# A transformer kernel on one core: latent queries turned by DMA transposes instead of TensorE, latent keys scaled once with both norm weights, dilated keys joined in place

### What is the reference?

```python
def hybrid_layer(x, norm_g, w_in, ...):
    h = rmsnorm(x, norm_g)
    proj = h @ w_in
    (a_b, a_c, a_x, a_z, c_q, c_kv, k_pe, b_z, dq, dk, dv, c_z, gate_pre) = jnp.split(proj, SPLIT_POINTS, axis=-1)
    ...
    q = (rmsnorm(c_q, q_a_norm_g) @ w_uq).reshape(B, S, MLA_HEADS, MLA_QK)
    kv = (rmsnorm(c_kv, kv_a_norm_g) @ w_ukv).reshape(B, S, MLA_HEADS, MLA_NOPE + MLA_V)
    k_nope, v = jnp.split(kv, [MLA_NOPE], axis=-1)
    k = jnp.concatenate([k_nope, jnp.broadcast_to(k_pe[:, :, None, :], (B, S, MLA_HEADS, MLA_ROPE))], axis=-1)
    q = rmsnorm(q, mla_q_norm_g)
    k = rmsnorm(k, mla_k_norm_g)
    q = jnp.concatenate([q[..., :MLA_NOPE], apply_rope_2(q[..., MLA_NOPE:], cos, sin)], axis=-1)
    k = jnp.concatenate([k[..., :MLA_NOPE], apply_rope_2(k[..., MLA_NOPE:], cos, sin)], axis=-1)
    o_b = causal_block_attention(q.transpose(0, 2, 1, 3), k.transpose(0, 2, 1, 3), v.transpose(0, 2, 1, 3),
                                 MLA_QK ** -0.5)
    ...
    dq = rmsnorm(dq.reshape(B, S, DIL_GROUPS, DIL_HEADS, DIL_HEAD_DIM), dil_q_norm_g[:, None, :])
    dk = rmsnorm(dk.reshape(B, S, DIL_GROUPS, DIL_HEADS, DIL_HEAD_DIM), dil_k_norm_g[:, None, :])
    # for each of 3 groups: dilated_group_attention(dq, dk, dv, ...), merged by log-sum-exp
    ...
    merged = g_a * (y_a @ w_out_a) + g_b * (y_b @ w_out_b) + g_c * (y_c @ w_out_c)
    return x + merged @ w_o
```

### What was edited?

In each layer the eight latent queries of both token blocks go through two jobs of the transposing path. Each job packs 8 heads of 96 columns into slots of 128, so that the transfer stays 128x2048; what lies in the 32 spare columns is not used. Only latent keys are still turned by TensorE, all in chunk 7. The two norm weights of latent attention and the scale are multiplied into one column at the start of the layer, and the copy of the keys applies it. Dilated keys are joined directly into `dil_k`, as the queries were, and scaled there in place. The jobs get a new order: dilated 0 to 3, latent 0 and 1, dilated 4 and 5, units. The wait for the join of the job before moves from ScalarE's pack to the SyncE queue, ahead of the transfer; the pack waits for the transfer before it to have read `planes`.

```diff
--- before.py
+++ after.py
@@ -390,19 +390,28 @@
 
         SWAPS = {swap_before(f, i): packed_count(f, i) for f in range(2) for i in range(1, FF_STEPS - 2)}
 
+        JOBS = ([("dil", j) for j in range(4)] + [("mla", n) for n in range(TOK)]
+                + [("dil", 4), ("dil", 5)] + [("unit", u) for u in range(UNITS_LAYER)])
+        SWAP_AT = (22, 32, 36, 40, 42, 44, 48, 50, 52, 55, 59, 63, 67, 70, 74, 78, 82)
+
+        def job(kind, n, l):
+
+            return At(JOBS.index((kind, n)) + 1, l, len(JOBS))
+
         def dil_job(j, l):
 
-            return At(j + 1, l, 2 * DIL_GROUPS + UNITS_LAYER)
+            return job("dil", j, l)
+
+        def mla_job(n, l):
+
+            return job("mla", n, l)
 
         def unit_job(u, l):
 
-            return dil_job(2 * DIL_GROUPS + u, l)
-
-        DIL_SWAP_AT = (22, 32, 36, 40, 44, 48)
-        LAYER_SWAPS = {At(LAYER_AT, l, LAYER_TILES) + 52 + 15 * u // 4: unit_job(u, l)
-                       for l in range(LAYERS) for u in range(UNITS_LAYER)}
-        LAYER_SWAPS.update({At(LAYER_AT, l, LAYER_TILES) + at: dil_job(j, l)
-                            for l in range(LAYERS) for j, at in enumerate(DIL_SWAP_AT)})
+            return job("unit", u, l)
+
+        LAYER_SWAPS = {At(LAYER_AT, l, LAYER_TILES) + at: job(*what, l)
+                       for l in range(LAYERS) for what, at in zip(JOBS, SWAP_AT)}
 
         def by_word(v):
 
@@ -593,6 +602,8 @@
                                            ).then_inc(hidden_swapped, 16)
                 if t in LAYER_SWAPS:
                     sp.wait_ge(planes_packed, LAYER_SWAPS[t])
+                    if LAYER_SWAPS[t] > 1:
+                        sp.wait_ge(planes_joined, LAYER_SWAPS[t] - 1)
                     sp.dma_start_transpose(swapped.rearrange("p (b s) -> p b s", s=P), planes[:, :]
                                            ).then_inc(planes_swapped, 16)
                 if PLACE_LAST[t] is not None:
@@ -1121,10 +1132,32 @@
                     act.wait_ge(*freed(fill_of(1 + j), l))
                     act.activation(probs[:, :], norm[:, (j + 1) % 2, :], ACT.Square).then_inc(dil_squares, 1)
 
-                def planes_pack(job, words):
-
-                    if job > 1:
-                        act.wait_ge(planes_joined, job - 1)
+                def planes_free(count):
+
+                    if count > 1:
+                        act.wait_ge(planes_swapped, 16 * (count - 1))
+
+                def mla_pack(n):
+
+                    if n == 0:
+                        act.wait_ge(mla_ready, At(1, l, 1))
+                    planes_free(mla_job(n, l))
+                    words = qk[:, n, 0:MLA_HEADS, :].rearrange("p h n -> p (h n)")
+                    words = words.bitcast(U16).rearrange("p (h n w) -> p w h n", h=MLA_HEADS, w=2)
+                    act.activation(planes.rearrange("p (w h n) -> p w h n", w=2, n=P)[:, :, :, 0:QK], words, ACT.Copy
+                                   ).then_inc(planes_packed, 1)
+
+                def mla_keys_copy(r):
+
+                    act.wait_ge(mla_turned, At(r + 1, l, 2))
+                    first = MLA_HEADS + 4 * r
+                    act.activation(mla_t[0:QK, first:first + 4, :].rearrange("p h s -> p (h s)"),
+                                   wide((6, 4)[r], 1024)[0:QK, :], ACT.Copy, scale=lp[0:QK, L_GCOL + 1:L_GCOL + 2]
+                                   ).then_inc(mla_copied, 1)
+
+                def planes_pack(count, words):
+
+                    planes_free(count)
                     act.activation(by_plane(planes), by_word(words.bitcast(U16)), ACT.Copy).then_inc(planes_packed, 1)
 
                 def dil_pack(j):
@@ -1136,12 +1169,8 @@
 
                     act.wait_ge(planes_joined, dil_job(j, l))
                     g = j - DIL_GROUPS
-                    dst = dil_k[:, 4 * g:4 * g + 4, :]
-                    turned = probs_t.rearrange("p (f s) -> p f s", f=4)
-                    if g:
-                        dst = dst.rearrange("p f (r a) -> p f r a", r=STRIDE)
-                        turned = turned.rearrange("p f (a r) -> p f r a", r=STRIDE)
-                    act.activation(dst, turned, ACT.Copy, scale=lp[:, L_DK + g:L_DK + g + 1]).then_inc(dil_copied, 1)
+                    k_ = dil_k[:, 4 * g:4 * g + 4, :]
+                    act.activation(k_, k_, ACT.Copy, scale=lp[:, L_DK + g:L_DK + g + 1]).then_inc(dil_copied, 1)
 
                 def probs_pack(u):
 
@@ -1153,13 +1182,6 @@
                     u = c - 9
                     if c > 1:
                         refill(t)
-                    if c == 8:
-                        for r in range(2):
-                            act.wait_ge(mla_turned, At(r + 1, l, 4))
-                            act.activation(mla_t[0:QK, 4 * r:4 * r + 4, :].rearrange("p h s -> p (h s)"),
-                                           wide((6, 4)[r % 2], 1024)[0:QK, :], ACT.Copy,
-                                           scale=lp[0:QK, L_GCOL + r // 2:L_GCOL + r // 2 + 1]
-                                           ).then_inc(mla_copied, 1)
                     if c == 3:
 
                         chunk_done(t)
@@ -1215,17 +1237,20 @@
                         act.wait_ge(*freed(fill_of(c - 1), l))
                         act.activation(pre, pre, ACT.Tanh, scale=0.5).then_inc(gate_squashed, 1)
                     refill(t + 1)
-                    if 7 <= c <= 9:
-                        key_gain(c - 4)
-                    if 4 <= c <= 8:
+                    if 4 <= c <= 6:
                         dil_pack(c - 3)
+                    if c == 7:
+                        mla_pack(0)
+                        key_gain(3)
                     if c == 8:
-                        for r in range(2, 4):
-                            act.wait_ge(mla_turned, At(r + 1, l, 4))
-                            act.activation(mla_t[0:QK, 4 * r:4 * r + 4, :].rearrange("p h s -> p (h s)"),
-                                           wide((6, 4)[r % 2], 1024)[0:QK, :], ACT.Copy,
-                                           scale=lp[0:QK, L_GCOL + r // 2:L_GCOL + r // 2 + 1]
-                                           ).then_inc(mla_copied, 1)
+                        mla_keys_copy(0)
+                        mla_keys_copy(1)
+                        dil_pack(4)
+                    if c == 9:
+                        key_gain(4)
+                        dil_pack(5)
+                    if c == 10:
+                        key_gain(5)
                     if c == 2:
                         act.wait_ge(lora_turned, At(1, l, 1))
                         for k in range(3):
@@ -1241,6 +1266,8 @@
                         exps(At(UB + u + 1, l, UNITS_LAYER), rows2[u])
                     refill(t + 2)
                     refill(t + 3)
+                    if c == 7:
+                        mla_pack(1)
                     if 0 <= u < UNITS_LAYER:
                         probs_pack(u)
                     if c == 21:
@@ -1793,7 +1820,8 @@
 
                 step.mark(dve.scalar_tensor_tensor(lp[:, L_DK:L_DK + 3], lp[:, L_DQ:L_DQ + 3], HEAD ** -0.5,
                                                    lp[:, L_DK:L_DK + 3], ALU.mult, ALU.mult))
-                step.mark(dve.tensor_scalar(lp[:, L_GCOL:L_GCOL + 1], lp[:, L_GCOL:L_GCOL + 1], QK ** -0.5, None, ALU.mult))
+                step.mark(dve.scalar_tensor_tensor(lp[:, L_GCOL + 1:L_GCOL + 2], lp[:, L_GCOL:L_GCOL + 1], QK ** -0.5,
+                                                   lp[:, L_GCOL + 1:L_GCOL + 2], ALU.mult, ALU.mult))
                 if l:
                     refill(base)
                 x_rest(3 + l, 1)
@@ -1879,32 +1907,37 @@
 
                     dve.wait_ge(planes_swapped, 16 * unit_job(u, l))
                     dve.wait_ge(values_ready, At(UB + u, l, UNITS_LAYER))
-                    if u == 0:
-                        dve.wait_ge(dil_copied, At(3, l, 3))
                     dve.tensor_copy(by_word(probs_t.bitcast(U16)), by_plane(swapped)).then_inc(planes_joined, 1)
 
                 def dil_join(j):
 
                     dve.wait_ge(planes_swapped, 16 * dil_job(j, l))
-                    if j >= DIL_GROUPS:
-                        dve.wait_ge(values_ready, At(UB, l, UNITS_LAYER))
-                        if j > DIL_GROUPS:
-                            dve.wait_ge(dil_copied, At(j - DIL_GROUPS, l, 3))
-                        dve.tensor_copy(by_word(probs_t.bitcast(U16)), by_plane(swapped)).then_inc(planes_joined, 1)
+                    keys, g = divmod(j, DIL_GROUPS)
+                    dst = (dil_k if keys else dil_q)[:, 4 * g:4 * g + 4, :].rearrange("p f s -> p (f s)").bitcast(U16)
+                    if keys and g == 0:
+                        dve.tensor_copy(by_word(dst), by_plane(swapped)).then_inc(planes_joined, 1)
                         return
-                    dst = dil_q[:, 4 * j:4 * j + 4, :].rearrange("p f s -> p (f s)").bitcast(U16)
-                    dst = dst.rearrange("p (f r a h) -> p h f r a", f=8, r=STRIDE, h=2)
```

(47 more changed lines are left out.)

### What did one profiled run look like?

One profiled execution on the slowest core, in us unless ns is written; L12 is line 12 of the kernel. 1 busy time (PEld: TensorE's weight loads), 2 busy tenths in 40 slices (PEclk: granted clock), 3 DMA queues, 4 the chain that ended last, 5 costly groups with the idle time before them and its releaser, 6 DMA issues.

```text
span 1268.0 us, 17729 instructions
## 1 busy us (share of the span) xinstructions
PE 1262.8 (100%) x7028; PEld 1070.7 (84%) x7028; DVE 916.8 (72%) x1050; ACT 778.3 (61%) x1014; POOL 84.1 (7%) x77
## 2 busy tenths in 40 slices
PE   9999999999999999999999999999999999999999
PEld 7888888987778888888888899888888889998887
DVE  6576556687987855556678787966867878798575
ACT  6676545568755666655676965554467687656441
POOL 0000000000000100000144000000012520000000
PEclk9999999999999999999999999999999999999999
DMA  9786737542466776663687767675658786657562
GB/s 349 235 289 228 220 102 251 174 122 83 150 229 209 242 232 203 210 229 125 170 240 191 228 206 208 185 226 177 208 170 248 193 221 219 202 157 226 181 199 83
DMA packets 144323, 254.33 MB, mean 201 GB/s; under 512 B 87024, under 2 KB 87152, under 8 KB 144112
## 3 DMA queue, kind: packets, MB, share of 16 engines
q1 hardware_dynamic: 141360, 244.35, 62.1%
q10 hardware_dynamic: 2880, 8.84, 2.2%
HBM read 232.19 MB, written 1.05 MB: 184 GB/s over the span
## 4 chain that ended last, share of the span: by engine, by line
PE 94%; DVE 3%; ACT 1%; issue 1%; DMA 1%; SPq 0%; POOL 0%; ACTq 0%; another core or an unknown queue 0%; DVEq 0%; POOLq 0%
PE psum L2097 24%; PE psum L2118 24%; PE psum L2098 24%; PE psum L2103 5%; PE psum L2150 5%; PE psum L2104 5%; PE psum L2296 2%; PE psum L2165 2%; PE psum L2550 1%; DVE w_lo L1308 1%; PE psum L2396 1%; DMA raw<-weights 1%; PE psum L2536 0%; PE psum L2313 0%; ACT w_hi L685 0%
## 5 line engine op out<-in xcount | busy, mean ns | idle before, releaser
L1308 DVE TENSOR_TENSOR w_lo<-raw,w_hi 128x1024 fp32r<-128x1024 f32 x219 | 265.6, 1222 | 139.6 <-ACT w_hi L685 138.3
L685 ACT ACTIVATE w_hi<-raw 128x1024 fp32r<-128x1024 f32 x219 | 228.8, 1055 | 121.9 <-PE psum L2118 74.1
L2097 PE MATMUL psum<-w_hi,x_hi 128*128 128x512 f32 x552 | 216.9, 393 | 0.0
L2098 PE MATMUL psum<-w_hi,x_lo 128*128 128x512 f32 x552 | 214.6, 389 | 0.0
L1308 DVE TENSOR_TENSOR y_lo<-raw,y_hi 128x1024 fp32r<-128x1024 f32 x139 | 168.8, 1221 | 51.6 <-ACT y_hi L685 50.8
L685 ACT ACTIVATE y_hi<-raw 128x1024 fp32r<-128x1024 f32 x139 | 145.9, 1055 | 60.3 <-PE psum L2118 24.5
L2118 PE MATMUL psum<-w_lo,x_hi 128*128 128x512 f32 x552 | 170.0, 389 | 0.0
L2097 PE MATMUL psum<-y_hi,x_hi 128*128 128x512 f32 (+1 forms) x376 | 147.5, 392 | 0.0
L2098 PE MATMUL psum<-y_hi,x_lo 128*128 128x512 f32 (+1 forms) x376 | 146.3, 389 | 0.0
L2097 PEld LDWEIGHTS psum<-w_hi,x_hi 128*128 128x128 f32 x552 | 103.8, 188 | 23.2 <-issue 2.0
L2118 PEld LDWEIGHTS psum<-w_lo,x_hi 128*128 128x128 f32 x552 | 103.7, 188 | 21.7 <-DVE w_lo L1308 0.4
(11 more groups left out here) (228 smaller groups left out, 2313.3 us busy)
## 6 DMA issues: line engine op xcount, KB each, us to landing
raw<-weights SPq DMA_DIRECT2D x406, 512.0 KB, 4.3
probs<-weights SPq DMA_DIRECT2D x8, 512.0 KB, 5.2
probs_t<-weights SPq DMA_DIRECT2D x8, 512.0 KB, 5.3
arena<-gains ACTq DMA_DIRECT2D x7, 512.0 KB, 4.5
arena<-gate_bias ACTq DMA_DIRECT2D x6, 512.0 KB, 4.5
norm<-x_feat SPq DMA_DIRECT2D x4, 256.0 KB, 5.1
res<-x SPq DMA_DIRECT2D x2, 512.0 KB, 8.4
arena<-lru_w ACTq DMA_DIRECT2D x1, 1024.0 KB, 4.7
```

Of the source, the lines that this page charges most:

```text
L685: act.activation(slot(t)[0], raw_place(t), ACT.Copy).then_inc(hi_ready, 1)
L1308: dve.tensor_tensor(lo, raw_place(t), hi.bitcast(F32), ALU.subtract).then_inc(lo_ready, 1)
L2097: pe.matmul(out_, l_hi, r_hi, start=start, stop=False, skip_group_check=skip)
L2098: pe.matmul(out_, l_lo, r_hi, start=False, stop=False, skip_group_check=skip)
```

### What were the times without the change?

| what | value |
|---|---|
| median time, three runs | 1270.24 us (1269.85 to 1270.84) |
| profiled execution, its time and span | 1270.06 us, 1268.0 us |
| TensorE busy, granted clock | 1262.8 us (100%), 1.00 |
| VectorE, ScalarE busy | 916.8 us (72%), 778.3 us (61%) |
| the chain that ended last, share of TensorE | 94% |
| VectorE, ScalarE busy from 600 to 700 us | 77%, 70% |
| VectorE, ScalarE busy from 960 to 1060 us | 78%, 78% |
| pack on ScalarE (L1128), 128x2048 of 16 bits | 1.90 us |
| join on VectorE (L1893, L1884), 128x2048 of 16 bits | 1.35 us |
| join with regrouping (L1899), two copies of 128x1024 | 1.41 us |
| transposing transfer of unit 0 (721.12 us) | 1.59 us |
| PSUM copy of turned latent heads (L1159, L1225) | 1.10 us, eight in all |

### What happened to the run time?

The edit cost 0.79% of the run time.

The changed kernel takes 1280.3 us in the median of four executions (1277.95 to 1282.24), against 1270.15 us before. The ratio is 1.0079, with a 95% interval of 1.0067 to 1.0092: a loss of about 10 us where 3.8 us of gain were forecast.

The account below looks back on a forecast made before the run. TensorE, busy 100% of the span, was taken as the bound: 3.74 us of transposes plus a 0.35 us wait removed, 4.1 us in sum, gives 1266.1; 0.3 us allowed for small waits gives 1266.4 us, range 1265.4 to 1269.9.

Parts of the forecast that it names:

- the price of the removed work: On TensorE's queue, 16 of 32 transposes per layer go: 1.87 us per layer, 3.74 us for two layers.
- The further 0.35 us in the forecast's sum: At the first scores, in one layer: the 0.35 us wait for the last key copy should go too.
- the two latent jobs: Added packs, transfers and joins off TensorE: start at 686.2, at most 13.9 us, end near 700.1; scores come at 703.9.
- It fits by 2 us: Unit 0's transfer waits for the last dilated keys' join; unit 0's join ends at 730.1, values start at 732.1.
- The wait for the transfer: Between the last dilated keys' join and unit 0's join: 1.6 us taken for unit 0's transfer.
- The start of the chain: On VectorE, the maximum of unit 1, ahead of the last dilated keys' join, was taken to end at 725.7.
- the way to the other side: Chain 4 us later (3.71 us transfer, late-load copy), TensorE waits 2 to 3 us per layer, 1272; slower by over 0.2%: 0.10.
- work taken off its queue shortens the run one for one: TensorE, busy 100%: removed work is won in full; work given to other engines is free unless TensorE waits for it.

Follow-up runs that it names:

- run 4: Not a label of a run: in "this very chain, run 4 us late" it says that the chain runs 4 us later than the forecast reckoned.

### Why was the prediction wrong?

The forecast was 1266.4 us, 0.3% faster: 16 transposes of latent queries per layer leave TensorE, which is busy all the time, and all that is added is done by other engines in their free time. The measured time is 1280.3 us, 0.8% slower than 1270.15.

**The main cause.** The change moved the joins of the last dilated keys on VectorE from ahead of the attention units into them. The join of the very last keys then stood behind the mask and maximum of unit 1, and the one buffer `swapped`, in which every transposing transfer lands, could not take the turned probabilities of unit 0 before it. In the first layer their transfer was issued at 731.99 us, though they were packed at 725.99, and TensorE waited 3.6 us in the first layer and 4.6 us in the second for the values of unit 0. With that one join moved ahead, to the end of the chunk before, the kernel took 1271.97 us instead of 1280.3: both waits were gone. With ScalarE's scalings of the last keys put behind the packs of the probabilities instead, it took 1277.23 us and both waits stayed. With both moved it took 1266.43 us and none of these waits was left: the place of the join is worth some 8 us, that of the scalings some 5 us on top of it. Without the two added latent jobs, but with the packs, joins and scalings of the dilated keys in their new places, the kernel was still 4.7 us slower than the kernel before (1274.71 us). So it is the order on VectorE and ScalarE that makes the loss. The added jobs make it larger as long as that order stands (in the first layer the join of unit 0 ended 1.6 us sooner without them), and cost nothing once it is mended.

**Right: the price of the removed work.** The forecast took 1.87 us per layer from the start of the block of transposes to the next load. From the turns of the latent keys to the first scores the change won 1.85 and 1.77 us in the two layers. The kernel before without the transposes and without the copies that belong to them took 1266.21 us, 3.5 us less. The further 0.35 us in the forecast's sum, a wait ahead of the first scores of the kernel before, was not to be won: it was idle time of the weight loads alone, and the matmuls ran without a gap there (TensorE busy 100%).

**Right, by a smaller margin: the two latent jobs.** They were said to end near 700.1 us, 3.8 us before the scores need them. The first began 1.7 us later than was allowed for, behind the transfer of the job before (687.93 instead of 686.2), and in the first layer the second ended at 703.1, with the scores at 704.2. So 1.1 us were left. In the changed kernel no wait stood ahead of the scores of unit 0, and with both orders mended the time was 1266.43 us; with the scalings alone moved, the scores waited 0.37 us for the second job in the second layer.

**Wrong: "It fits by 2 us".** This is the step that failed. The forecast saw the chain (maximum of unit 1, join of the last keys, transfer, join of unit 0, values) and put its end at 730.1 us for values at 732.1. It ended at 737.1. Two terms were missing:
- The wait for the transfer. The forecast took 1.6 us, the length of the transfer's row. The join that waits for it begins 2.0 us after the end of that row (733.73 to 735.76); from issue to the waiting engine it is 3.8 us. The Trainium skill, page "DMA: Bandwidth & Descriptors", section "Anatomy of one DMA", puts a fixed cost of about 2.0 us on a transfer that GpSimd issues, most of it the confirmation that the last byte has landed, before the semaphore is written. The transfer here is issued by SyncE, and its gap of 2.0 us is of the same size; no run here shows what fills it.
- The start of the chain. The forecast kept the maximum of unit 1 where it was before, ending at 725.7; it ended at 730.6 (729.36 + 1.22), 4.9 us later. ScalarE stood 2.8 us ahead of the scaling of the second group of dilated keys, which waits for a VectorE join, and then packed the last keys, all ahead of the exponentials of unit 0: these began at 719.1 instead of 714.2. VectorE can mask unit 1 only when unit 0 is packed. With the scalings behind the packs instead, the transfer of unit 0 came 2.1 us sooner in the first layer (729.87), and TensorE's wait in the second was 4.6 us as before. So the scalings explain a part of the delay; that the pack of the last keys (1.9 us) ahead of the exponentials makes up part of the rest is argued from its place, and no run has it moved.

**Wrong in size: the way to the other side.** The forecast named this very chain, run 4 us late, as its strongest rival, with waits of 2 to 3 us per layer and 1272 us. The chain ran 7.0 us late (737.1 instead of 730.1), and not for the rival's reason, a transfer of 3.71 us: the transfer's row was 1.74 us long. TensorE lost 4.45 and 4.58 us in waits, those for late value copies (1.25 and 0.26 us of idle weight loads) among them, and the rival left out what follows a wait: TensorE then runs at a granted clock of 0.5, that is 1.2 instead of 2.4 GHz, for some us (0.50 from 737 to 740 us, 1.00 again from 744). Behind the two waits this cost 1.42 and 2.19 us with no idle time at all. The Trainium skill, page "TensorE: Matmul & The Clock Gate", Part 1, says that the clock is halved when the engine has been idle and comes back with activity; the traces agree for these two waits of 3.6 and 4.6 us. Together waits and clock are 12.6 us of loss against 3.6 us of gain.

**Wrong in form: "work taken off its queue shortens the run one for one".** The forecast took every microsecond removed from TensorE as a microsecond won. With the 16 transposes alone left out of the kernel before, the time was 1271.03 us, no gain: TensorE arrived 1.9 us earlier at the first scores and waited 2.1 and 2.2 us there for a ScalarE copy. An engine at 100% in the page says that nothing holds it up now, not by how much the others are ahead of it. In the kernel before that was nothing at this place: a wait of 0.35 us of the weight loads already stood there.

### What carries over to other kernels?

When a fully busy engine gets less to do, look up, for each thing that it consumes in the next stretches, how long ahead of its use that is ready; the smallest of these margins caps the gain, and a change that also moves the producers can turn it into a loss. Where several jobs share one buffer, the statement that empties it is on the path of every later job: put it where its data lands, not behind work that waits for other engines. Price a transfer from its issue to the start of the instruction that waits for it, not by the length of its row.

### What did the runs show of the hardware?

- A transposing transfer of 128x2048 elements of 16 bits takes 1.6 to 1.7 us on its row when the queue is free, and 5.3 and 6.0 us when four weight loads of 512 KB are ahead of it (rows of 706.91 and 1044.90 in the changed kernel). A VectorE join that waits for it began 2.0 to 2.2 us behind the end of the row: 2.03 and 2.04 us for unit 0 in the two layers of the changed kernel, 2.06 and 2.19 us for the latent jobs of its first layer.
- A transfer that waits on the SyncE queue holds all loads behind it: from 728 to 732 us the DMA engines of the changed kernel were at 1% and 4 GB/s, with 242 GB/s from 720 to 724 us and 374 GB/s from 736 to 740 us. In the second layer they moved nothing from 1068 to 1072 us.
- A wait of 2.1 to 2.7 us of TensorE's weight loads was followed by the low clock in some places and not in others. With the transposes alone left out, the wait of 2.10 us in the first layer was followed by it and that of 2.21 us in the second was not. The times of these kernels spread accordingly: with the last dilated join moved alone, the executions with a mean granted clock of 1.000 took 1268.9 to 1270.5 us and those with 0.997 took 1273.9 and 1274.1 us, while the executions of the kernels without such waits lay within 2.0 us (kernel before), 1.7 us (both moves) and 0.8 us (query transposes and their copies left out) of each other.
